# Encoder trunk on one core: a softmax step's maximum moved ahead of the preceding normalization, and the split of a query unit's successor weights moved four slots earlier

**Trace summary.** One profiled execution on the slowest core, in us unless ns is written; L12 is line 12 of the kernel. 1 busy time (PEld: TensorE's weight loads), 2 busy tenths in 40 slices (PEclk: granted clock), 3 DMA queues, 4 the chain that ended last, 5 costly groups with the idle time before them and its releaser, 6 DMA issues.

```text
span 1722.2 us, 23946 instructions
## 1 busy us (share of the span) xinstructions
PE 1655.3 (96%) x9564; PEld 1592.3 (92%) x9564; DVE 1069.7 (62%) x1618; ACT 677.6 (39%) x1087; POOL 104.0 (6%) x61
## 2 busy tenths in 40 slices
PE   5999899999999999999999999889999999999997
PEld 5999888999999999999999777679999999999997
DVE  5432574577676577477643665567757747756764
ACT  4333243454243144144332555455424413423430
POOL 4000200000000000000223222200000000000000
PEclk8999999999999999999999999999999999999999
DMA  4122002222222222212211000012221232221222
GB/s 130 50 62 64 26 10 74 62 61 62 84 65 75 60 74 74 74 51 67 80 56 50 25 21 19 8 54 60 61 84 54 66 92 62 68 78 51 74 74 74
DMA packets 193902, 104.92 MB, mean 61 GB/s; under 512 B 3808, under 2 KB 191200, under 8 KB 193792
## 3 DMA queue, kind: packets, MB, share of 16 engines
q1 hardware_dynamic: 193312, 102.25, 21.0%
q0 software_dynamic: 144, 0.79, 0.2%
q10 hardware_dynamic: 336, 0.35, 0.1%
HBM read 100.23 MB, written 3.15 MB: 60 GB/s over the span
## 4 chain that ended last, share of the span: by engine, by line
PE 87%; DVE 5%; ACT 4%; issue 3%; DMA 0%; POOL 0%; ACTq 0%; DVEq 0%; SPq 0%; POOLq 0%
PE unit_ps L515 14%; PE unit_ps L517 13%; PE unit_ps L516 13%; PE unit_ps L789 12%; PE unit_ps L791 12%; PE unit_ps L790 12%; PE unit_ps L932 2%; DVE negmax L1805 1%; PE misc_ps L656 1%; DVE w_lo L1378 1%; PE misc_ps L642 1%; PE misc_ps L889 1%; PE misc_ps L515 1%; PE misc_ps L517 1%; PE misc_ps L516 1%
## 5 line engine op out<-in xcount | busy, mean ns | idle before, releaser
L789 PE MATMUL unit_ps<-h_pair,w_hi 128*128 128x384 f32 x1232 | 413.2, 335 | 3.1 <-ACT t L1250 3.0
L791 PE MATMUL unit_ps<-h_pair,w_lo 128*128 128x384 f32 x1232 | 412.5, 335 | 0.0
L790 PE MATMUL unit_ps<-h_pair,w_hi 128*128 128x384 f32 x1232 | 412.4, 335 | 0.0
L515 PE MATMUL unit_ps<-pair_b,w_hi 128*128 128x384 f32 x960 | 323.1, 337 | 5.9 <-DVE w_lo L1378 5.0
L517 PE MATMUL unit_ps<-pair_b,w_lo 128*128 128x384 f32 x960 | 321.2, 335 | 0.0
L516 PE MATMUL unit_ps<-pair_b,w_hi 128*128 128x384 f32 x960 | 321.1, 335 | 0.0
L789 PEld LDWEIGHTS unit_ps<-h_pair,w_hi 128*128 128x128 f32 x1232 | 231.9, 188 | 4.2 <-ACT t L1250 3.6
L790 PEld LDWEIGHTS unit_ps<-h_pair,w_hi 128*128 128x128 f32 x1232 | 232.0, 188 | 0.0
L791 PEld LDWEIGHTS unit_ps<-h_pair,w_lo 128*128 128x128 f32 x1232 | 231.9, 188 | 0.0
L515 PEld LDWEIGHTS unit_ps<-pair_b,w_hi 128*128 128x128 f32 x960 | 180.5, 188 | 8.0 <-DVE w_lo L1378 6.3
L1024 ACT ACTIVATE w_hi<-w_raw 128x1024 fp32r<-128x1024 f32 (+2 forms) x86 | 82.4, 959 | 266.3 <-PE unit_ps L517 201.9
(11 more groups left out here) (232 smaller groups left out, 2194.1 us busy)
## 6 DMA issues: line engine op xcount, KB each, us to landing
w_raw<-in_w_gate SPq DMA_DIRECT2D x22, 512.0 KB, 3.9
w_raw<-in_w_up SPq DMA_DIRECT2D x22, 512.0 KB, 5.2
w_raw_more<-in_w_gate SPq DMA_DIRECT2D x22, 512.0 KB, 4.0
w_raw_more<-in_w_up SPq DMA_DIRECT2D x22, 512.0 KB, 5.2
w_raw<-in_w_down SPq DMA_DIRECT2D x24, 384.0 KB, 3.6
w_raw_more<-in_w_down SPq DMA_DIRECT2D x24, 384.0 KB, 3.6
w_raw<-in_ab_w_in SPq DMA_DIRECT2D x17, 512.0 KB, 4.0
w_raw<-in_c_w_in SPq DMA_DIRECT2D x12, 512.0 KB, 3.9
```

Of the source, the lines that this page charges most:

```text
L515: pe.matmul(out, w_hi, m_hi, start=start, stop=False)
L789: pe.matmul(out, hi, m_hi, start=starts and k == 0, stop=False, skip_group_check=True)
L790: pe.matmul(out, hi, m_lo, start=False, stop=False, skip_group_check=True)
L791: last = pe.matmul(out, lo, m_hi, start=False, stop=k == HK - 1, skip_group_check=True)
```

**Starting point.**

| | before |
|---|---|
| median of three runs | 1723.06 us (1722.36 to 1724.66) |
| the profiled execution, its own time | 1723.94 us |
| its span, first to last instruction | 1722.2 us |
| TensorE busy | 1655.3 us (96%) |
| VectorE busy | 1069.7 us (62%) |
| ScalarE busy | 677.6 us (39%) |
| GpSimd busy | 104.0 us (6%) |
| mean granted TensorE clock | 0.985 |

**Computes.**

```python
def c_mixer(x, norm_g, w_in, qn_g, kn_g, w_out):
    h = rms_norm(x, norm_g)
    q, k, v = jnp.split(h @ w_in, [ATTN_HEADS * HEAD_DIM, (ATTN_HEADS + KV_HEADS) * HEAD_DIM], axis=-1)
    ...
    def block(qblk):
        sc = jnp.einsum('bqkgd,bskd->bkgqs', qblk, k).astype(jnp.float32) * scale
        pr = jax.nn.softmax(sc, axis=-1).astype(v.dtype)
        return jnp.einsum('bkgqs,bskd->bqkgd', pr, v)
```

**Patch.** The loop of a query unit now puts all six S events first and then the six N events. A slot therefore lists S(r + 1) ahead of N(r), and on VectorE M(r + 1) stands ahead of N(r). TensorE, ScalarE and GpSimd have no work of their own under the N event, so that this part reorders VectorE alone. Since the N events now stand behind the S events but still ahead of the next head's, rotation and sums keep their place behind both.

The table `PREP_SLOT` is emptied. The split of the weights that follow a query unit moves on ScalarE and VectorE from the end of slot 4 to the end of slot 0.

```diff
     if _kind == "q":
         for _r in range(HEAD_STEPS):
             _put(_at + 11 + _r, "scores", _j * HEAD_STEPS + _r)
+        for _r in range(HEAD_STEPS):
             _put(_at + 12 + _r, "softmax", _j * HEAD_STEPS + _r)
...
-PREP_SLOT = {n: 4 for n, kind, _ in QK if kind == "q"}
+PREP_SLOT = {}
```

**Outcome.** The kernel now needs 1.6% less time.

The kernel after took 1696.12 us (median of four runs, 1693.99 to 1697.29) beside 1723.17 us for the kernel before on the same chip: a ratio of 0.9841, interval 0.9824 to 0.9858, or 27 us less. The prediction was 1706.0 with a range from 1699 to 1714.

A forecast was written before the change was run, and what follows sets the result against it. TensorE, 96% busy, was taken to be held up by chains between VectorE and ScalarE in layer 1's attention. Gains of 9.5 us (heads 0 to 4) and 7.5 us (last three) made 17.0, from 1723.06 to 1706 us, range 1699 to 1714.

The forecast's parts named there:

- Maximum first: On VectorE in a head, maxima ahead of normalizations: E(1) 1.0 and E(2) 2.5 us closer to E(0), S(4), S(5) unwaiting.
- the gain of a steady head: Attention heads 0 to 4: V starts at 1011.25 against 1013.19, 1.9 us a head, 9.5 us for five.
- The split in slot 0: Slot 0: ScalarE's high part just fits ahead of V, VectorE's low part takes 2.0 us; no loss, bound 0.5 a head.
- the last three heads: Heads woven into the output projection's units: gains of 1.2, 4.2 and 2.1 us, 7.5 together, bounded by 4 and 10.
- The rival "clock": TensorE's half-speed stretch of 6.83 us from 1082.95 goes with the waits: 3.4 us more, 1702.6 us, chance 0.13.
- ScalarE takes it back: Ahead of V, the weights' high part falls on the path: 1.05 us in each of seven heads, 1713 us, chance 0.17.
- Does nothing: In the heads, ScalarE's other work and not M holds E, so S stays late: 1723 us, chance 0.07.
- slower: On VectorE, N(r) queues behind a waiting M(r + 1): 0.5 us in 48 steps loses 24 us, 1730 us, chance 0.05.

The follow-up runs named there:

- the partial swaps: Kernel before with its split kept in slot 4, and only M(1) to M(3), or only M(4) and M(5), ahead of normalization: 1708.16 and 1712.34 us.

**Why the prediction was right in direction and too small.**

*Maximum first.* Right in its mechanism and nearly in its numbers: E(1) 1.07 us closer to E(0) (1.0 foreseen), E(2) 2.54 closer (2.5 foreseen), S(4) and S(5) without a wait. The two kernels with some of the swaps show that each of them matters: the early ones for S(4) to F(4), the late ones for the sums and V.

Its sum went wrong in size: 9.5 us for the first five heads, 7.5 for the last three and nothing for the clock, where the two profiles have 11.7, 9.6 and 5.1.

*The first step that failed: the gain of a steady head.* The prediction took 1.9 us. It let 0.15 us of each of three waits (F(3), F(4), sums) be hidden by a matmul, and placed V at 15.38 us behind E(0) with a wait of 0.1 left. V came at 14.97 without a wait, and the head shrank by 2.42. The waits of the earlier trace rows count whole, as the partial swaps show: 0.66 and 1.50 us left of them put a head 0.70 and 1.45 above the floor. The matmuls' own rows show less idle time at the same places before (0.16 us at F(4), 0.19 at the sums), but it is the waits of the weight loads that add up to the head. The rows had the floor in them (23.46 less 2.64 is 20.82, and it is 21.00), and the prediction did not use it. Over five heads: 11.7 us where the sum had 9.5.

*The split in slot 0.* The low part took 2.01 us (2.0 foreseen), and with N(5) at 1.71 us behind it the head stands 0.04 us above the floor (no loss foreseen). That V would be the tightest point of the sum was right to 0.04 us: 1.05 us more on ScalarE made a head 1.08 longer. But the prediction credited taking the split out of the middle of a head with a gain "in the numbers above", and that share isn't there: the order alone brings 20.5 of the 21.7 us at full clock and the same time, and the split alone brings 7.1 at full clock and loses 5.2 of them to half rate. Behind the new order its place moves time from one head to another: the second of the last three is 18.63 us with it and 20.51 without, the one ahead of it 21.02 against 20.67 at full clock; the difference of the two kernels, 1.2 us at full clock, is within the spread of the runs.

*The second step that failed: the last three heads.* The prediction took 1.2, 4.2 and 2.1 us; measured at full clock are 2.1, 5.0 and 2.5, that is 9.6 against 7.5, just inside its bound of 10. The chain from S(4) to V in the second head was to last 7.25 us and took 6.50, from this S(4) to V at 1089.26; the second row is N(3):

```profile
1082.76 0.36 PE L516 MATMUL misc_ps<-kpair,pair_b 128*128 128x256 f32 x1
...
1084.19 1.12 DVE L1816 TENSOR_SCALAR t<-t,expsum 128x512 f32<-128x512 f32 x1
```

N(3) with its reciprocal took 1.31 us and not 1.5, and the evacuation 0.39 and not 0.55. On ScalarE each of E(5), the head's high part and the weights' high part was put 0.1 to 0.2 us too long: in the trace one begins some 0.1 us before the one ahead of it ends. In the first head the split did cost 0.8 us, as the kernel with it in slot 1 shows, but the waits that went were worth more.

*The third: the clock.* It was left out of the sum because no row showed that waits bring half rate on. The profile after had 10.2 us less of it with TensorE at work, 5.1 us of time, and over all runs the loss fell from 24.8 to 19.9 us, while the time at full clock fell by 21.7. So some 22 of the 27 us are chains and 5 the clock. The rival "clock" had one stretch of 6.83 us in mind; three stretches of the kernel before went, wholly or in half. That waits can bring half rate on is shown for the steady heads by V's wait of 2.27 us, repeated in each of them. Which wait brought on the stretches of the kernel before, or whether any did, no run shows: four of its five steady heads, with 2.64 us of waits each, have none. Why these stretches went stays open, above all for the one from 1209.24 in the block behind the attention.

*The rivals.* "ScalarE takes it back" is real in the old order with the split in slot 0, and in the new order in two of the last heads, where it costs 0.8 and 0.9 us. "Does nothing" and "slower" fell: ScalarE's idle time ahead of E(1) and E(2) was VectorE's queue, and N(3) and N(4) were in time for their F.

The Trainium skill, SBUF — State Buffer, section "Who interferes with whom", says that where a VectorE instruction contends with GpSimd for the port pair they share, whoever issues first holds it for the whole instruction and the other blocks, and that a reduction on this chip never contends. Here M(4) took 0.42 us in the middle of GpSimd's sum and N(3), the same engine's scaling right behind it, 1.02 rather than 0.49: the trace agrees, and the order of the change profits from it.

**What to carry to other kernels.**

Within a queue, put the instruction that another engine's next step waits for ahead of the one that has slack, and above all ahead of one that a neighbour can block; the order of five pairs was worth everything here, and behind that order the place of a 1 us split next to nothing. Count the waits of a stage's weight loads for other engines whole, as the partial swaps had it here, and leave out the gaps that every variant keeps. When waits are removed or added, compare the granted clock of the stage as well as the time, and compare stages at full clock where TensorE has work all along.

**What the runs showed of the hardware.**

- Half rate came with waits far shorter than a pause between stages, but not with each of them. V waited 2.27 us in a head of 23 us with the high part made three times, and the profile has 3.41 to 6.83 us at 1.2 GHz in each of five heads; 1.19 or 1.20 us did so in six heads of the kernel with the split alone, 1.18 us in none of these heads with the high part made twice, and one wait of 2.26 us in the kernel before brought none. The Trainium skill, TensorE: Matmul & The Clock Gate, "What's actually happening", has the throttled clock as the default and activity release it; half rate behind V's wait fits that, and the other rows show that the length of the wait alone doesn't decide it.
- One kernel's time spreads with the clock: 10 us over eight runs of the kernel after, 16 us over twelve runs of the kernel with the split alone, while their times at full clock agree within some 4 us. Part of this lies in stages that the change doesn't touch.
- GpSimd is held up as well. Its product took 2.60 us in the kernel after, where it began under the weights' low part, and 1.80 us in the kernel with the order alone, where that low part was elsewhere; the low part itself took 2.01, 1.52 and 1.23 us in slots 0, 1 and 4.
